# Hybrid decoder layer on eight cores: the first mixer's end in projection-first order, the second norm's root on ScalarE, other write-back periods, and own banks for the last down groups

**Profiler page.** The page is one execution under the profiler, slowest core; times in us unless marked ns, Lnnn a source line. Parts: engine busy times, 40 slices in busy tenths (PEclk is TensorE's granted clock), DMA queues, the critical chain, the costliest instruction groups (busy, mean ns, idle before and its releaser), DMA issues.

```text
span 1560.3 us, 27031 instructions; the slowest of 8 cores (1549.8 to 1560.3 us)
## 1 busy us (share of the span) xinstructions
PE 1470.6 (94%) x8374; PEld 707.0 (45%) x8534; DVE 906.3 (58%) x1545; ACT 787.3 (50%) x1477; POOL 237.5 (15%) x498
## 2 busy tenths in 40 slices
PE   5859996998999999999999999999999999999997
PEld 2434442444444444444444444544444444444443
DVE  2665753566555675457655575566765577555752
ACT  4644572354653556435573455635565355644521
POOL 4311221121020210202011110201102020111100
PEclk9989998999999999999999999999999999999999
DMA  9999999589432974238533474327642395433741
GB/s 185 196 219 190 200 213 238 137 180 305 158 102 75 253 276 154 86 101 295 175 116 102 177 250 143 113 75 249 223 143 70 92 319 174 131 114 119 234 120 55
DMA packets 73867, 263.52 MB, mean 169 GB/s; under 512 B 8192, under 2 KB 8320, under 8 KB 73600
## 3 DMA queue, kind: packets, MB, share of 16 engines
q1 hardware_dynamic: 55584, 196.23, 38.8%
q0 software_dynamic: 18144, 65.54, 20.9%
HBM read 255.97 MB, written 41.94 MB: 191 GB/s over the span
## 4 chain that ended last, share of the span: by engine, by line
PE 86%; DMA 7%; issue 3%; ACT 1%; DVE 1%; POOL 1%; SPq 0%; DVEq 0%; POOLq 0%; ACTq 0%
PE ps L815 36%; PE ps L773 18%; PE ps L644 15%; PE ps L787 6%; DMA wsl<-w_down 3%; PE ps L640 3%; PE ps L608 2%; DMA xt<-x 2%; DMA wsl<-wscr 1%; DMA out<-xt 1%; PE ps L689 1%; PE ps L672 1%; PE ps L636 1%; PE ps L729 1%; PE ps L753 1%
## 5 line engine op out<-in xcount | busy, mean ns | idle before, releaser
L815 PE MATMUL ps<-shared,wsl 128*128 128x512 bf16 x2753 | 612.6, 381 | 14.2 <-ACT shared L939 6.3
L815 PEld LDWEIGHTS ps<-shared,wsl 128*128 128x128 bf16 x2816 | 274.7, 98 | 341.1 <-issue 20.5
L773 PE MATMUL ps<-wsl,actT 128*128 128x512 bf16 x1376 | 320.6, 379 | 8.8 <-DMA wsl<-w_down 5.0
L946 ACT ACTIVATE shared<-ps,csts 128x512 f32<-128x512 f32 x176 | 136.6, 776 | 254.6 <-PE ps L815 254.3
L644 PE MATMUL ps<-uT,wsl 128*128 128x512 bf16 x1062 | 240.4, 382 | 2.7 <-ACT uT L853 1.4
L1067 DVE SCALAR_TENSOR_TENSOR shared<-ps,csts,shared 128x511 f32<-128x511 f32 x176 | 131.5, 747 | 119.4 <-ACT carry L949 119.4
L773 PEld LDWEIGHTS ps<-wsl,actT 128*128 128x128 bf16 x1408 | 132.1, 98 | 150.4 <-issue 11.9
L644 PEld LDWEIGHTS ps<-uT,wsl 128*128 128x128 bf16 x1088 | 105.0, 98 | 131.0 <-issue 12.0
L983 DVE SCALAR_TENSOR_TENSOR ubf<-xt,stat,nw3s 128x1024 bf16<-128x1024 f32 x64 | 82.2, 1284 | 107.8 <-POOL stat L1101 49.2
L1069 DVE SCALAR_TENSOR_TENSOR shared<-ps,csts,shared 128x510 f32<-128x510 f32 x176 | 131.8, 749 | 18.7 <-DVE shared L1067 0.5
L826 ACT ACTIVATE ubf<-xt 128x512 bf16<-128x512 f32 x128 | 79.1, 621 | 64.2 <-DVE xt L1050 34.9
(11 more groups left out here) (115 smaller groups left out, 1644.5 us busy)
## 6 DMA issues: line engine op xcount, KB each, us to landing
wsl<-wscr SPq DMA_DIRECT2D x308, 512.0 KB, 4.9
wscr<-wsl SPq DMA_DIRECT2D x47, 512.0 KB, 12.0
xt<-x POOLq DMA_DIRECT2D x28, 512.0 KB, 7.5
out<-xt POOLq DMA_DIRECT2D x28, 512.0 KB, 7.9
wsl<-w_in POOLq DMA_DIRECT2D x22, 512.0 KB, 23.7
wsl<-w_up POOLq DMA_DIRECT2D x21, 512.0 KB, 16.4
wsl<-w_gate POOLq DMA_DIRECT2D x11, 512.0 KB, 16.2
wsl<-w_down POOLq DMA_DIRECT2D x10, 512.0 KB, 28.1
```

The costliest lines, as they stand in the source:

```text
L773: m = e.matmul(ps[bank], lhsT=actT[:, c, cols(s)], rhs=w[:, fc, :], start=(c == 0), stop=(c == NFC - 1))
L815: m = e.matmul(ps[bank], lhsT=w[:, kc, cols(c % 2)], rhs=vT[:, kc, :], start=(kc == 0), stop=(kc == KC - 1))
L946: e.activation(out=cA[c % 2], in_=src, func=AF.Identity, scale=convw[:, c, 2:3], bias=convb[:, c:c + 1])
```

**Starting point.**

| what | before |
|---|---|
| median of 3 runs (lowest to highest) | 1559.02 us (1558.38 to 1560.35) |
| profiled execution, its own time | 1561.87 us |
| its span (slowest core, core 6) | 1560.3 us |
| spans of the other cores | 1549.8 to 1558.8 us |
| TensorE busy | 1470.6 us (94%) |
| VectorE, ScalarE, GpSimd busy | 906.3 us (58%), 787.3 us (50%), 237.5 us (15%) |
| HBM read, written | 255.97 MB, 41.94 MB |

**Computes.**

```python
u = rmsnorm(h, norm_mix_w)                       # first norm
proj = u @ w_in                                  # 1024 x 2816
o_hg  = rmsnorm(hgrn2(...)) * silu(hg)           # recurrent half of the mixer
o_att = sliding_window_attention_with_sinks(...) # attention half
h = h + concatenate([o_hg, o_att]) @ w_out       # "op", 1024 x 1024
v = rmsnorm(h, norm_ffn_w)                       # second norm: n2q, n2s, n2b
gate = causal_depthwise_conv(v @ w_gate, conv_w, conv_b)
h = h + (silu(gate) * (v @ w_up)) @ w_down       # "gu", then "dn"; 2816 wide
return rmsnorm(h, final_norm_w)
```

**Change tried.** The end of the first mixer is put in another order: op(2) and op(3) come ahead of the transposes of earlier subtiles, and n2q(3) ahead of n2b(1). The root of the second norm moves from GpSimd (add, pow) to ScalarE (Ln, Exp), in all tiles, and its squares go to the attention's probability buffer instead of `ubf`. Five of the eleven w_in tiles are written back in their first use instead of the second, and the w_down tiles in their second use instead of the first. Each of the eight down groups of the last tile gets a PSUM bank of its own; before, they shared two. In the other mixers dn(5), dn(2) at the end become dn(4), dn(3). At the start, casts are issued at other points of GpSimd's order, and the constants are loaded after x.

```diff
@@ -216,25 +216,23 @@
         yield from at("kv", s, 1)
         if s >= 1:
             yield from at("mx", s - 1)
-        if s == 3:
-            yield from at("n2s", 0)
         if s >= 2:
             yield from at("op", s - 2)
         yield from at("o", s)
         yield from at("one", s)
-        if s == 3:
-            yield from at("n2b", 0)
         if s >= 2:
             yield from at("n2q", s - 2)
+    yield from at("n2s", 0)
     yield from at("mx", 3)
+    yield from at("op", 2)
     yield from at("n2s", 1)
-    yield from at("op", 2)
-    yield from at("n2b", 1)
+    yield from at("n2b", 0)
     yield from at("n2q", 2)
     yield from at("op", 3)
+    yield from at("n2q", 3)
+    yield from at("n2b", 1)
     yield from at("n2s", 2)
     yield from at("n2b", 2)
-    yield from at("n2q", 3)
     yield from at("n2s", 3)
     yield from at("n2b", 3)

@@ -291,10 +289,10 @@
     yield from at("op", 3)
     yield from at("n2q", 3)
     yield from at("n2b", 2)
-    yield from dn(5)
+    yield from dn(4)
     yield from at("n2s", 3)
     yield from at("n2b", 3)
-    yield from dn(2)
+    yield from dn(3)


 def ffn_stage(t):
@@ -376,7 +374,7 @@
         if use == 1:
             copy_at[mat, ti] = copies
             copies += a * b
-        back = {"in": 2, "up": 1 + ti % 3}.get(mat, 1)
+        back = {"in": 1 + (IN_W.index(ti) < 5 if mat == "in" else 0), "down": 2, "up": 1 + ti % 3}.get(mat, 1)
         stream.append((src[:, o:o + a * b], a, b, copy_at[mat, ti], use <= back, use == back))

     for t in range(NT + 1):
@@ -491,7 +489,7 @@
         a_c0, a_cst = sem("a_c0"), sem("a_cst")
         a_q1, a_q2, a_qf, a_n1, a_n2 = sem("a_q1"), sem("a_q2"), sem("a_qf"), sem("a_n1"), sem("a_n2")
         a_fA, a_fB, a_fC, a_fX, a_eb = sem("a_fA"), sem("a_fB"), sem("a_fC"), sem("a_fX"), sem("a_eb")
-        a_gs, a_ktok = sem("a_gs"), sem("a_ktok")
+        a_gs, a_ktok, a_e2, a_r2 = sem("a_gs"), sem("a_ktok"), sem("a_e2"), sem("a_r2")
         a_aq, a_vt, a_ak, a_akc = sem("a_aq"), sem("a_vt"), sem("a_ak"), sem("a_akc")
         a_Sbf, a_osq, a_rl, a_rs = sem("a_Sbf"), sem("a_osq"), sem("a_rl"), sem("a_rs")
         a_P, a_mxb, a_cy, a_sl = sem("a_P"), sem("a_mxb"), sem("a_cy"), sem("a_sl")
@@ -503,7 +501,7 @@
         v_den, v_rec, v_oa = sem("v_den"), sem("v_rec"), sem("v_oa")
         v_down, v_op, v_c1, v_c2, v_bd, v_act = sem("v_down"), sem("v_op"), sem("v_c1"), sem("v_c2"), sem("v_bd"), sem("v_act")
         g_ms, g_id, g_cst, g_P, g_e1, g_r1 = sem("g_ms"), sem("g_id"), sem("g_cst"), sem("g_P"), sem("g_e1"), sem("g_r1")
-        g_e2, g_r2, g_ef, g_rf = sem("g_e2"), sem("g_r2"), sem("g_ef"), sem("g_rf")
+        g_ef, g_rf = sem("g_ef"), sem("g_rf")
         g_va0, g_b1, g_b2 = sem("g_va0"), sem("g_b1"), sem("g_b2")


@@ -556,6 +554,9 @@
         def one_bank(t):
             return 0 if t == 0 else 6

+        def down_bank(t, nh, pair, si):
+            return 4 * nh + 2 * pair + si if t == NT - 1 else (0, 3)[si]
+
         def gu_banks(c):
             return ((6, 7), (4, 5), (2, 3))[c % 3]

@@ -563,9 +564,13 @@

             kind, t = step[0], step[1]
             if kind == "n1q" and t == 0:
-                return (0, 1, 2, 4)[step[2]]
+                return (0, 2, 2, 2)[step[2]]
+            if kind == "in" and t == 0:
+                return min(w_in_at(t, in_tile(step[2])), 5) + NW
             if kind == "in":
                 return w_in_at(t, in_tile(step[2])) + NW
+            if kind == "keep" and t == 0:
+                return w_out_at(t, 0) + NW
             if kind == "dn" and step[3] == 1 and step[5] == 0 and t + 1 < NT and (step[2] == 0 or step[4] >= 3):
                 return w_down_at(t, step[2], step[4]) + NW
             if kind == "op" and t == 0:
@@ -754,15 +759,15 @@
                 elif kind == "dn":
                     nh, pair, ti, si = step[2:]
                     n, c0 = DOWN_TILES[ti]
-                    s, bank = pair * 2 + si, (0, 3)[si]
+                    s, bank = pair * 2 + si, down_bank(t, nh, pair, si)
                     if ti == 0:
-                        if nh == 0 and pair == 0:
-                            if t + 1 < NT:
-                                e.wait_ge(*read_out(t + 1, last_in_bank((0, 3)[si])))
-                            elif si == 0:
-                                e.wait_ge(v_down, n_dadd(t - 1, 1, 1, 0))
-                            else:
-                                e.wait_ge(v_act, n_c(t, 20))
+                        if t == NT - 1:
+
+                            last = [(v_down, n_dadd(t - 1, 1, 1, 0)), (a_n2, n_s(t, 3)), (v_act, n_c(t, 20)), (v_act, n_c(t, 20)),
+                                    (v_act, n_c(t, 19)), (v_act, n_c(t, 19)), (v_act, n_c(t, 21)), (v_act, n_c(t, 21))]
+                            e.wait_ge(*last[bank])
+                        elif nh == 0 and pair == 0:
+                            e.wait_ge(*read_out(t + 1, last_in_bank(bank)))
                         else:
                             e.wait_ge(v_down, n_dadd(t, nh, pair, si) - 2)
                     if nh == 0 and pair == 0 and si == 0:
@@ -926,13 +931,22 @@
                     e.wait_ge(v_down, n_dadd(t, 1, s // 2, s % 2))
                     square_half(xt[xb][:, s, :], ubf[s % 2], 1, 32 + 4 * s).then_inc(a_qf, 1)
                 elif kind == "n2q":
-                    s = step[2]
+
+                    s = step[2]
+                    xin, n = xt[xb][:, s, :], 16 + 4 * s
                     if s >= 2:
-                        e.wait_ge(p_n2, n_s(t, s - 2))
+                        e.wait_ge(a_q2, 2 * n_s(t, s - 2))
                     e.wait_ge(v_op, 8 * t + 2 * s + 1)
-                    square_half(xt[xb][:, s, :], ubf[s % 2], 0, 16 + 4 * s)
+                    square_half(xin, PT[s % 2].rearrange("p m q -> p (m q)"), 0, n).then_inc(a_q2, 1)
+                    e.wait_ge(a_q2, 2 * n_s(t, s) - 1)
+                    e.activation(out=stat[:, n + 3:n + 4], in_=stat[:, n:n + 1], func=AF.Identity, bias=EPS).then_inc(a_e2, 1)
                     e.wait_ge(v_op, 8 * t + 2 * s + 2)
-                    square_half(xt[xb][:, s, :], ubf[s % 2], 1, 16 + 4 * s).then_inc(a_q2, 1)
+                    square_half(xin, PT[s % 2].rearrange("p m q -> p (m q)"), 1, n).then_inc(a_q2, 1)
+                    e.wait_ge(a_e2, 2 * n_s(t, s) - 1)
+                    e.wait_ge(a_q2, 2 * n_s(t, s))
+                    e.activation(out=stat[:, n + 1:n + 2], in_=stat[:, n + 2:n + 3], func=AF.Ln, bias=stat[:, n + 3:n + 4]).then_inc(a_e2, 1)
+                    e.wait_ge(a_e2, 2 * n_s(t, s))
+                    e.activation(out=stat[:, n + 1:n + 2], in_=stat[:, n + 1:n + 2], func=AF.Exp, scale=-0.5).then_inc(a_r2, 1)
                 elif kind == "n2b":
                     s = step[2]
                     e.wait_ge(p_n2, n_s(t, s))
@@ -976,10 +990,12 @@
                         e.wait_ge(d_nw, 16)
                     if kind == "n2s" and t == 0 and s == 0:
                         e.wait_ge(d_nw2, 16)
-                    ready, done, nw, n = (g_r1, v_n1, 0, 4 * s + 1) if kind == "n1s" else (g_r2, v_n2, 1, 16 + 4 * s + 1)
+                    ready, done, nw, n = (g_r1, v_n1, 0, 4 * s + 1) if kind == "n1s" else (a_r2, v_n2, 1, 16 + 4 * s + 1)
                     e.wait_ge(ready, n_s(t, s))
                     if kind == "n1s" and t == 0 and s >= 2:
                         e.wait_ge(p_n1, n_s(t, s - 2))
+                    if kind == "n2s":
+                        e.wait_ge(p_n2, n_s(t, s - 2)) if s >= 2 else e.wait_ge(p_n1, n_s(t, s + 2))
                     e.scalar_tensor_tensor(out=ubf[s % 2][:], in0=xt[xb][:, s, :], scalar=stat[:, n:n + 1], in1=nw3[:, nw, :], op0=ALU.mult, op1=ALU.mult).then_inc(done, 1)
                 elif kind == "in":
                     name = step[2]
@@ -1047,7 +1063,7 @@
                     nh, pair, si = step[2:]
                     xs = xt[xb][:, pair * 2 + si, nh * 512:(nh + 1) * 512]
                     e.wait_ge(p_dn, n_dend(t, nh, pair, si))
-                    e.tensor_tensor(out=xs, in0=ps[(0, 3)[si]], in1=xs, op=ALU.add).then_inc(v_down, 1)
+                    e.tensor_tensor(out=xs, in0=ps[down_bank(t, nh, pair, si)], in1=xs, op=ALU.add).then_inc(v_down, 1)
                 elif kind == "op":
                     s = step[2]
                     for nh in range(2):
@@ -1145,8 +1161,6 @@
                         e.affine_select(out=pt[:, 1], in_=pt[:, 1], pattern=[[0, 4], [1, P]], compare_op=ALU.is_ge, fill=0.0, base=0, channel_multiplier=-1).then_inc(g_P, 1)
                 elif kind == "n1q":
                     rstd(4 * step[2], a_q1, g_e1, g_r1, n_s(t, step[2]))
-                elif kind == "n2q":
-                    rstd_halves(16 + 4 * step[2], a_q2, g_e2, g_r2, n_s(t, step[2]))
                 elif kind == "fq":
                     rstd_halves(32 + 4 * step[2], a_qf, g_ef, g_rf, n_s(t, step[2]))
                 elif kind == "keep":
@@ -1172,10 +1186,10 @@
         @block.sync
         def _(e):
```

(2 more changed lines are left out.)

**Predicted.** TensorE, busy 94% of the span, was taken to set the end, so only its idle or lower-clock stretches could shrink. Gains of 8, 17, 2 and 1 us sum to 28, less 2, giving 1533 us, between 1524 and 1547 us.

**Outcome.** New time over old: 0.9906, so faster.

| what | before | after |
|---|---|---|
| median of 20 runs each | 1560.58 us | 1547.67 us |
| ratio after to before, 95% interval | | 0.9906 [0.9885, 0.9928] |
| profiled execution, its own time | 1561.87 us | 1547.51 us |
| its span (slowest core) | 1560.3 us (core 6) | 1546.0 us (core 0) |

The kernel became 0.94% faster, about 14.6 us, where 26 us were forecast. The ratio leaves out the slow runs, in which the cores of one die ran at a lower clock, while the medians take in all 20 and so differ by only 12.9 us. One correction to what stands ahead of the prediction: with the new expression the first five w_in tiles of the stream's order keep their write-back in the second use, and the other six are written back in the first use. So six casting loads of the second token tile became plain ones, not five, and six write-backs moved into the first token tile.

A forecast was written before the change was run, and what follows sets the result against it.

The forecast's parts named there:

- the mechanism that the forecast named: Second mixer: w_down's write-backs leave SyncE's queue just ahead of the w_out loads; TensorE had waited 9.7 us for w_out.
- traffic in the second tile would be ahead of TensorE: Second mixer: with write-backs moved and five casting loads made plain, transfers keep ahead though TensorE arrives 8 us sooner.
- 17 us for the second tile's mixer stage: Second mixer: waits for w_out and w_down and the low clock, nearly 14 + 4 us, shrink; 17 us counted.
- casting loads of w_in that become plain ones: Second mixer: five casting loads become plain ones, counted within the 17 us.
- The new order at the end of the first mixer: First mixer's end: both projections go ahead, squares, root and scaling follow directly; gate and up starts about 8 us earlier.
- Own banks for the last down groups: Last down groups: own banks remove waits of 1.1 + 0.9 us, 2 us.
- Fewer casts ahead of the first norms: Kernel start: fewer casts ahead of the first norms gain 1 us.
- The 2 us taken off for the write-backs moved into the first tile: First tile: five write-backs join already dense transfers and can delay its last gate and up tiles; 2 us deducted.
- The additional w_down casts in the third tile's mixer: Third mixer: additional w_down casts should be hidden, since the DMA share there is only 0.28.
- The strongest way to the other side: Third mixer's w_out loads delayed, first tile stalled over 10 us; about 30 us given back, 1563 us; slower given 0.04.

**Why the forecast had the direction right and the size too large.**

**The main cause.** The change made the kernel 14.6 us faster because the w_down tiles are written back in their second use instead of the first. That alone is worth 15.9 us (give or take 5.7 us by the two intervals): with both write-back periods put back the kernel was 6.4 us faster than before, with only w_in's put back 22.3 us. Between these two runs the loads of w_out for the second tile's mixer moved forward: SyncE issued them from 221.22 us on instead of between 235.75 and 250.54 us, because w_down's write-backs, which had stood ahead of them and between them, were gone, and TensorE's 8.4 us of waits for them went. This is the mechanism that the forecast named. The other period, w_in's, took back 7.6 us (give or take 4.5), and the remaining parts are the 6.4 us.

**The step that failed.** The forecast was 1533 us, 26 us less than before, with a range up to 1547 us; the median of all runs came to 1547.67 us. It said that traffic in the second tile would be ahead of TensorE, although TensorE arrives earlier there, and counted 17 us for the second tile's mixer stage. It also counted the casting loads of w_in that become plain ones as a help. The mixer did give 17.6 us (79.2 to 61.6 us). But a new stall arose in the input stage ahead of it, which grew from 44.1 to 56.0 us. The plain loads of w_in came late there. The timeline of TensorE in the changed kernel (core 0; start, length, work, idle before and what ended it; L649 is the input projection, wscr the scratch):

```profile
202.30 3.61 PE L649 MATMUL ps<-uT,wsl 128*128 128x512 bf16 x16 [0.89 <-DMA wsl<-w_in]
207.17 7.31 PE L649 MATMUL ps<-uT,wsl 128*128 128x512 bf16 x31 [1.26 <-DMA wsl<-w_in]
220.26 4.60 PE L649 MATMUL ps<-uT,wsl 128*128 128x512 bf16 x15 [3.99 <-DMA wsl<-wscr]
228.58 2.70 PE L649 MATMUL ps<-uT,wsl 128*128 128x512 bf16 x8 [3.71 <-DMA wsl<-wscr]
```

The chain of waits says how the last of these loads came to be late (start, length, what; L1197 is SyncE's write-back):

```profile
164.43 37.74 DMA wsl<-w_in
...
202.23 0.32 SPq L1197
202.72 25.73 DMA wsl<-wscr
...
228.58 2.70 PE ps L649 x8
```

SyncE stood until 202.23 us for a casting load to land before it could write that tile back. Then the scratch load of 512 KB took 25.73 us. The long service is the larger part, and its cause is shown, the w_down casts in GpSimd's queue at the same time: with the second tile's w_down casts held back until 224.8 us, the scratch loads were issued at the same times to within 1.2 us, the transfers of that stretch landed after a median of 11.6 us instead of 22.3 us, the input stage fell to 44.5 us, which is 11.5 of the 11.9 us that it had grown, and the kernel took 8.6 us less. If the order of issue has a share, it was not isolated: with the scratch loads issued ahead of the write-backs the kernel took 4.4 us less, no more than the measurement's uncertainty, and that edit delayed three w_down casts as well.

**Why the kernel before did not have this stall.** There, all eleven w_in tiles were casting loads, issued by GpSimd in the order of the stream, ahead of the w_down casts on the same queue. With that put back for w_in, the input stage is 43.9 us and w_down is what waits: its casts took a median of 34.4 us to land from 188 to 240 us, against 14.7 us in the changed kernel, and TensorE waited only 4.6 us for them (core 2). The change moved six of these loads, which were wanted first, to SyncE's queue, where they shared the engines with the w_down casts, which were wanted last. The Trainium skill says in "DMA: Bandwidth & Descriptors", "Queues, rings and completion order", that each DMA engine takes turns between the queues that have work for it. The trace agrees: in the kernel before, from 200 to 240 us on core 2, both queues had transfers outstanding all the time, and each moved 1176 packets.

**The other terms.**
- The new order at the end of the first mixer was sized at 8 us and gave 5.4 (48.3 to 42.9 us). The waits for the scaling went, but new ones came, which the forecast had put at nothing: in the changed kernel ScalarE holds the copy-out of subtile 1 behind both square halves, Ln and Exp of subtile 3, until 107.21 us. All transposes of the second norm share one PSUM bank, so the two last ones (L613) and the first gate and up matmul (L820) wait for copy after copy:

```profile
108.47 0.61 PE L613 MATMUL ps<-ident,ubf 128*128 128x128 bf16 x8 [3.01 <-ACT shared L953]
110.45 1.01 PE L613 MATMUL ps<-ident,ubf 128*128 128x128 bf16 x8 [1.37 <-ACT shared L953]
113.31 46.60 PE L820 MATMUL ps<-shared,wsl 128*128 128x512 bf16 x203 [1.86 <-ACT shared L953]
```

- Own banks for the last down groups were sized at 2 us and gave 2.6 up to the last matmul (116.7 to 114.1 us); TensorE has no wait left there. Behind the last matmul 1.3 us were lost again (9.6 to 10.9 us on every core). With both write-back periods put back this end takes 9.6 us, so the loss comes with the periods, in a way that stays open.
- Fewer casts ahead of the first norms were sized at 1 us; the start gave 1.5, but the first input stage lost 1.7, so nothing of it arrived. In the changed kernel TensorE waits 0.9 to 2.2 us on seven of the eight cores for a casting load of w_in in that stage; before, and with w_in's period put back, it has no such wait on any core, and with the period put back the stage is 47.8 instead of 49.9 us. The 2 us taken off for the write-backs moved into the first tile were about right, only in another place: the first gate and up stage did not change (79.3 and 79.5 us).
- The additional w_down casts in the third tile's mixer are hidden, as forecast. From 420 to 1440 us TensorE waits for no transfer on cores 0 and 2.
- Overlooked: one more piece of the down groups stands behind the last transpose, where dn(5), dn(2) became dn(4), dn(3). Before, gate and up waited 0.6 to 0.7 us per tile for the last copy-out of the second norm, 3.8 us in six tiles on core 0; after, that wait is gone, and the stages from the third input stage to the last gate and up are 2.7 us shorter. That the one causes the other was not tried by itself; the root on ScalarE is in these tiles too.

**The strongest way to the other side** was that the moved casts and write-backs would delay the w_out loads of the third tile's mixer and stall the first tile, and give back about 30 us. It was half right in kind: the moved transfers did cause new stalls, 11.9 us in the second input stage and 1.7 us in the first. The larger came from w_in's scratch loads, not from w_down in the third tile's mixer, and they did not eat the gain.

**What to carry to other kernels.**

Where transfers are dense, a plain load from a copy in HBM is not sure to be better than a slower casting load; here the move of six such loads and their write-backs cost 7.6 us. Moving it to another queue also takes away its place ahead of the later work. Before moving a load, look at what the other queue will have in flight at that time and when that is wanted; holding back a prefetch that is wanted late gave 8.6 us here, and no wait for it appeared. And when a stall is removed, ask what sets the stage before it: here two neighbouring stages ran into the same dense transfers, and of 17.6 us gained in one 11.9 us were lost in the other.

**What the runs showed of the hardware.**

Two queues that both had work got equally many packets through here, though a packet of one cost far more than one of the other. The DMA view of core 2 before the change, from 200 to 240 us, has casting loads in GpSimd's queue (q0) and write-backs in SyncE's (q1); it gives packets, MB and the share of the 16 engines' time:

```profile
q0 software_dynamic: 1176, 4.29, 73.6%
q1 hardware_dynamic: 1176, 4.29, 28.4%
```

On cores 0, 4 and 6 the two counts differ by at most 5. A casting packet took 2.6 times as long as the other. From these rows, as an estimate, 512 KB cost the engines 3.6 us as a casting load and 1.4 us as a write-back, so a tile in SyncE's queue took about 5 us of this stretch, not 1.4, because casts were queued beside it.

The view's bytes per second at a full DMA share depend on the kind of load. From 190 to 233 us it shows the rate of core 2 in 40 equal slices, first for the changed kernel, then with the w_down casts held back:

```profile
GB/s 137 133 187 232 198 255 202 194 236 225 236 198 168 160 213 251 274 259 236 240 175 175 160 175 236 213 267 221 206 198 187 198 290 366 373 252 194 217 217 210
```

```profile
GB/s 149 149 255 244 236 221 172 179 213 267 202 160 210 324 381 396 328 293 305 309 309 312 282 255 309 351 305 160 210 290 15 53 232 210 0 84 191 130 141 160
```

In the first the engines are busy with casts and scratch loads mixed, at about 160 to 270 GB/s for most of the stretch; in the second, from the 14th slice (about 204 us) on, plain loads run nearly alone at about 250 to 400 GB/s for 14 slices. Part of the difference is how the view counts. Over the whole run the change moved 2.6 MB from SyncE's queue to casts in GpSimd's; the view's total stayed at 263.5 MB, but the bytes read from HBM rose from 255.97 to 258.60 MB. So a casting load counts by what it writes and reads twice that, and neither a busy share of 1.0 nor the rate beside it says how soon a load will land.
